# Modulation tiles in halves: two rooms in one buffer of a fused transformer block

## The chip, the cores and the metric

The kernel runs on all 8 cores of one Trainium2 chip. Every core runs the same program on its own inputs. The metric is device time in microseconds, from start to end of one execution, of the slowest core. Each core has TensorE (matmuls, PE in the profile; its weight loads are PEld), VectorE (DVE), ScalarE (ACT), GpSimd (POOL) and SyncE (SP, which here issues most DMAs).

## The reference

One layer over 1024 latent tokens and 256 context tokens, width 1024: a half-step SwiGLU FFN (FFN one), a mixing layer of attention and gated linear attention, and a second SwiGLU FFN (FFN two), each between two RMS norms and with shift, scale and gate vectors (modulation) made from a conditioning vector:

```python
m_lat = jnp.split(jax.nn.silu(c) @ w_ada[l] + b_ada[l], N_MOD, axis=-1)
m_ctx = jnp.split((jax.nn.silu(c_ctx) @ w_ada[l] + b_ada[l])[None], N_MOD, axis=-1)
h_lat = ffn_sublayer(h_lat, norm_pre[l, 0], norm_post[l, 0], m_lat[0], m_lat[1], m_lat[2], ffn1_w_in[l], ffn1_w_out[l])
h_ctx = ffn_sublayer(h_ctx, norm_pre[l, 0], norm_post[l, 0], m_ctx[0], m_ctx[1], m_ctx[2], ffn1_w_in[l], ffn1_w_out[l])
# ffn: h = rmsnorm(x, g_pre) * (1 + scale) + shift;  a, b = split(h @ w_in);  y = (silu(a) * b) @ w_out
#      return x + 0.5 * gate * rmsnorm(y, g_post)
```

There are 9 modulation vectors of 1024 elements for the latent stream and 9 for the context (of the latter only the first five are needed). Each is a product of a 1024-vector with a 1024 x 1024 block of `w_ada`.

## The kernel before

FFN one's first product runs in 22 rounds, one per 128 columns of each half of `w_in` in a Strassen-like scheme: even rounds n make the values' part (`silu`), odd rounds the gates' part. A float32 product is made of three matmuls of split operands, high and low part (`split3`). Rounds 0 and 1 are plain; each round from 2 on has seven products of 128 x 512 (`product`, L741) and two context products (`context_product`, L760), in the order 0, 1, context, 2 to 6, context. The order of work on every engine is written out by hand in `first_tensor`, `first_scalar`, `first_vector` and `first_sync`, and engines meet at semaphores. In a round VectorE makes the low parts of eight weight splits (`s_low`, L714), four sums of weights for the next round (`s_sum`), seven additions of product results (`c11`, `u2`, `u4`, `c12`, `u3`, `c22`, `c21`) and in odd rounds also multiplications with the silu values (`times`), differences (`u_turn`), and, behind the round, the context's multiplication (`times_ctx`, L996 to L999). TensorE's first context product of an even round waits for that one; its first context product of an odd round waits for `silu` and `silu_ctx` on ScalarE. ScalarE makes the high parts (`s_high`, L704) into a ring of five, and waits before each until TensorE has read the room's earlier content.

Between these stands the modulation. It has 80 units (`UNITS`, L295): a unit is a 128 x 1024 tile of `w_ada`, multiplied with the conditioning vector and summed along its rows into one column of `mods` (`modulation`, L355: one VectorE instruction of 128 x 1024, and one that reads its accumulator). The tile is loaded by SP into the one buffer `ada_w` (512 KB), and the product is written over it. So the next tile's load waits until the sum before it is done. `UNIT_SLOTS` (L308) gives four places in a round (n, 0) to (n, 3), from (1, 2) on to (21, 2), without (7, 2); `unit(i)` in `first_vector` makes the sum at such a place, and `unit_load(i)` in `first_sync` issues the next unit's load, in SP's order among the stores of results (`u_store`) and the loads of the next weights (`w1_load`: two of 512 KB, released by the round's last `s_low`).

Units 0 to 23 take the context's condition, units 24 to 79 the latent's. `cond_one` holds first the one, then the other: between (7, 1) and (7, 3) SP loads it anew, ScalarE applies silu to it (`cond_latent_again`, called at L963 behind the last `s_high` of round 7 and ahead of those of round 8), and VectorE's unit 24 waits for that. Behind unit 79 the bias is added and the norms' gains are formed (`ada_gains`).

Of the kernel before, what the change touches and what calls it, by code (L numbers as in the profile page):

```python
# [21 lines left out]
P = 128  # L22
# [47 lines left out]
def build(nc, x_t, cond, cond_cols, w_shift, w_ada, b_ada, pre, post, f1_in, f1_out, f2_in, f2_out, w_ks, w_tm, w_ow,  # L70
          rope_wa, consts_d, mask_d, gnorm_d, w_qb, w_kvb, w_out, out):
    with ExitStack() as ctx:
# [20 lines left out]
        mods = put("mods", [P, 9, DK, 2], F32)  # L93
        bada_sb = put("bada_sb", [P, 9, DK, 2], F32)
# [194 lines left out]
        ada_in = sem("ada_in")  # L289
# [19 lines left out]
        UNIT_AT = {x: n for n, x in enumerate(UNIT_SLOTS[:len(UNITS)])}  # L309

        def ada_load(sp, n):
            if n == 0:
                sp.wait_ge(b_lo_s, B_LOWS)
            sp.wait_ge(ada_mul, ADA_A + n)
            if n == UNITS_C:
                sp.dma_start(cond_one[:, :], cond[0].partition_broadcast(P)).then_inc(cond_in, 16)
            sp.dma_start(ada_w[:, :], w_ada[UNITS[n][0] - DK]).then_inc(ada_in, 16)
# [54 lines left out]
        def ada_unit(dve, n):  # L372
            t, c = UNITS[n]
            m, k = divmod(t, DK)
            if n == UNITS_C:
                dve.wait_ge(cond_silu, 6)
            dve.wait_ge(ada_in, 16 * (n + 1))
            modulation(dve, mods[:, m, k, c:c + 1], ada_w[:, :], cond_one[:, :], ada_w[:, :])
            if n == len(UNITS) - 1:
                dve.wait_ge(ada_mul, ADA_A + n + 1)  # L380
# [597 lines left out]
        def first_vector(dve):  # L978
# [69 lines left out]
            def unit_one(i):  # L1048
                ada_unit(dve, UNIT_AT[1, i])

# [21 lines left out]
            for n in range(2, H):  # L1072
                value = n % 2 == 0

                def unit(i):
                    if (n, i) in UNIT_AT:
                        ada_unit(dve, UNIT_AT[n, i])

# [12 lines left out]
                c11(n)  # L1091
                s_low(dve, n, 5)
                s_low(dve, n, 6)
                unit(1)
                s_low(dve, n, 7)
                if n + 1 < H:
# [3 lines left out]
                unit(2)  # L1100
                u2(n)
                u4(n)
                c12(n)
                if n + 1 < H:
                    s_low(dve, n + 1, 1)
# [4 lines left out]
                unit(3)  # L1110
                if n + 1 < H:
                    s_low(dve, n + 1, 2)
                if not value:
# [13 lines left out]
        def first_sync(sp):  # L1127
            w1_load(sp, 2)
            ada_load(sp, 0)
            for n in range(1, H):  # L1130
                gate = n % 2 == 1

                def unit_load(i):
                    if (n, i) in UNIT_AT and UNIT_AT[n, i] + 1 < len(UNITS):
                        ada_load(sp, UNIT_AT[n, i] + 1)

# [7 lines left out]
                unit_load(1)  # L1144
                if n + 2 < H:
                    w1_load(sp, n + 2)
                if gate:
# [1806 lines left out]
```

## Time and profile before

Three executions took 1347.22, 1346.32 and 1352.5 us: the median is 1347.22 us. The profile is of one execution, of its slowest core; its own time isn't listed apart from these.

| | us |
|---|---|
| median of 3 | 1347.22 |
| lowest, highest | 1346.32, 1352.5 |
| profiled execution: span of its slowest core (1) | 1350.0 |
| spans of the other cores | 1328.5 to 1348.5 |
| TensorE busy | 1260.4 (93%) |
| VectorE busy | 917.2 (68%) |
| ScalarE busy | 545.0 (40%) |
| GpSimd busy | 249.1 (18%) |

FFN one's first product, with the modulation's units, lies between about 80 and 647 us of the span. All times inside an execution are counted from the span's start. Matmuls are pipelined, so TensorE's busy time is not time at its peak, but its gaps are gaps. "Idle before" in brackets is the time in which an engine did nothing just before an instruction, and the arrow names what ended it. The granted clock is the share of its full speed that TensorE was given, as a mean over the stretch.

### The profile page before, as it was taken

Reading aid. Unit: us, or ns where it says so; the run is one execution under the profiler, and the core shown is the slowest. Engines: PE = TensorE matmul, PEld = TensorE weight load, DVE = VectorE, ACT = ScalarE, POOL = GpSimd, SP = SyncE. Lnnn points to the kernel's source line nnn. Section 1 sums busy time; section 2 is a strip of 40 time slices with the busy share of each in tenths; the row PEclk is TensorE's granted clock in tenths of the full one; section 3 lists DMA queues with packets and bytes.
Section 4 is the critical chain, followed back from the end, with each engine's and each line's share of the span. In section 5 each row is a group of like instructions: output and inputs, shape, how many; then the busy total and the mean of one; then the engine's idle time right before and its main releaser. Section 6 shows DMA issues by size and latency. Waiting matters only on the chain.

```text
span 1350.0 us, 17118 instructions; the slowest of 8 cores (1328.5 to 1350.0 us)
## 1 busy us (share of the span) xinstructions
PE 1260.4 (93%) x6326; PEld 1033.1 (77%) x6326; DVE 917.2 (68%) x1360; ACT 545.0 (40%) x842; POOL 249.1 (18%) x358
## 2 busy tenths in 40 slices
PE   7799799999999999999999959999989999996996
PEld 2378688888888888888788847799678787575885
DVE  2867588878788887887766517887773343447884
ACT  3463222322222322323464316364562334346673
POOL 0035334434233333434100100000002100000000
PEclk9889899999999999999999989999999999997998
DMA  9523666766666676666797777476430000247891
GB/s 285 161 86 109 219 219 205 228 200 199 212 208 219 218 223 185 221 219 192 235 313 239 179 74 254 164 247 214 160 102 21 1 17 1 105 176 280 286 340 44
DMA packets 98101, 245.04 MB, mean 182 GB/s; under 512 B 15585, under 2 KB 29281, under 8 KB 95073
## 3 DMA queue, kind: packets, MB, share of 16 engines
q1 hardware_dynamic: 90274, 220.86, 51.5%
q0 software_dynamic: 7744, 23.08, 5.6%
q8 instruction: 51, 0.84, 0.3%
q14 instruction: 32, 0.26, 0.1%
HBM read 205.87 MB, written 38.03 MB: 181 GB/s over the span
## 4 chain that ended last, share of the span: by engine, by line
PE 65%; DVE 14%; DMA 12%; issue 5%; ACT 4%; SPq 0%; DVEq 0%; ACTq 0%
PE bank L61 19%; PE bank L63 18%; PE bank L62 18%; DMA ada_w<-in_w_ada 7%; DVE ada_w L356 2%; DVE u_f L980 2%; DMA yw_raw<-in_f_out 2%; PE bank L612 1%; DVE s_lo L717 1%; PE bank L1977 1%; DMA x<-in_x_t 1%; DMA yu_raw<-u_op 1%; PE bank L462 1%; DMA shift_w<-in_w_shift 1%; DVE v L994 1%
## 5 line engine op out<-in xcount | busy, mean ns | idle before, releaser
L61 PE MATMUL bank<-b_hi,s_hi 128*128 128x512 f32 x624 | 248.9, 399 | 9.1 <-DVE s_lo L717 5.2
L62 PE MATMUL bank<-b_lo,s_hi 128*128 128x512 f32 x624 | 244.6, 392 | 0.0
L63 PE MATMUL bank<-b_hi,s_lo 128*128 128x512 f32 x624 | 244.0, 391 | 0.0
L61 PEld LDWEIGHTS bank<-b_hi,s_hi 128*128 128x128 f32 x624 | 118.2, 189 | 35.1 <-DVE s_lo L717 5.6
L61 PE MATMUL bank<-yu_hi,yw_hi 128*128 128x512 f32 x308 | 122.0, 396 | 20.7 <-DVE yu_lo L1273 18.6
L63 PEld LDWEIGHTS bank<-b_hi,s_lo 128*128 128x128 f32 x624 | 117.9, 189 | 25.2
L62 PEld LDWEIGHTS bank<-b_lo,s_hi 128*128 128x128 f32 x624 | 118.2, 189 | 24.0 <-issue 1.7
L356 DVE CUSTOM_DVE_ANT_0 ada_w<-ada_w,cond_context 128x1024 f32<-128x1024 f32 x80 | 100.8, 1260 | 40.4 <-DMA ada_w<-in_w_ada 40.0
L63 PE MATMUL bank<-yu_hi,yw_lo 128*128 128x512 f32 x308 | 121.1, 393 | 0.0
L62 PE MATMUL bank<-yu_lo,yw_hi 128*128 128x512 f32 x308 | 120.8, 392 | 0.0
L61 PE MATMUL bank<-bc_hi,s_hi 128*128 128x256 f32 x352 | 103.7, 295 | 10.7 <-DVE v L999 5.9
L1270 DVE TENSOR_TENSOR yw_lo<-yw_raw,yw_hi 128x512 fp32r<-128x512 f32 x77 | 55.7, 724 | 77.0 <-ACT yw_hi L1258 76.5
L882 POOL DMA_DIRECT2D w2s<-in_f_out x88 | 62.2, 711 | 223.5 <-DMA w_s<-w2s 146.2
L62 PE MATMUL bank<-bc_lo,s_hi 128*128 128x256 f32 x352 | 102.9, 292 | 0.0
L63 PE MATMUL bank<-bc_hi,s_lo 128*128 128x256 f32 x352 | 102.8, 292 | 0.0
L712 ACT ACTIVATE s_hi<-w_raw 128x512 fp32r<-128x512 f32 x88 | 54.6, 628 | 97.7 <-PE bank L63 97.7
L712 ACT ACTIVATE s_hi<-comb 128x512 fp32r<-128x512 f32 x80 | 48.0, 625 | 109.9 <-PE bank L63 109.8
L717 DVE TENSOR_TENSOR s_lo<-comb,s_hi 128x512 fp32r<-128x512 f32 x80 | 55.4, 713 | 47.4 <-ACT s_hi L712 47.3
L1258 ACT ACTIVATE yw_hi<-yw_raw 128x512 fp32r<-128x512 f32 x77 | 48.6, 631 | 91.1 <-DMA yw_raw<-in_f_out 62.9
L61 PEld LDWEIGHTS bank<-yu_hi,yw_hi 128*128 128x128 f32 x308 | 58.6, 190 | 34.8 <-issue 17.6
L61 PEld LDWEIGHTS bank<-bc_hi,s_hi 128*128 128x128 f32 x352 | 70.9, 201 | 15.5 <-DVE v L999 8.1
L2384 DVE TENSOR_TENSOR g_lo<-g_raw,g_hi 128x2048 fp32r<-128x2048 f32 (+1 forms) x44 | 74.6, 1751 | 1.2 <-ACT g_hi L2093 1.1
(323 smaller groups left out, 2763.5 us busy)
## 6 DMA issues: line engine op xcount, KB each, us to landing
ada_w<-in_w_ada SPq DMA_DIRECT2D x80, 512.0 KB, 4.4
w_raw<-in_f_in SPq DMA_DIRECT2D x44, 512.0 KB, 6.2
g_raw<-in_f_in SPq DMA_DIRECT2D x11, 2048.0 KB, 13.5
yu_raw<-u_op SPq DMA_DIRECT2D x77, 256.0 KB, 4.4
w2s<-in_f_out POOLq DMA_DIRECT2D x88, 128.0 KB, 4.4
w_s<-w2s POOLq DMA_DIRECT2D x44, 256.0 KB, 3.3
u_op<-v SPq DMA_DIRECT2D x44, 256.0 KB, 4.9
yw_raw<-w_s SPq DMA_DIRECT2D x44, 256.0 KB, 3.5
```

Of the source, the lines that this page charges most:

```text
L61: pe.matmul(acc, w[0], x[0], start=start, stop=False)
L62: pe.matmul(acc, w[0], x[1], start=False, stop=False)
L63: return pe.matmul(acc, w[1], x[0], start=False, stop=stop)
L356: dve.tensor_tensor_reduce(out=junk, in0=w, in1=by, scale=1.0, scalar=0.0, op0=ALU.mult, op1=ALU.add, accum_out=out).then_inc(ada_mul, 1)
L462: pe.matmul(bank[:, norm_bank(q, n), 0:w], ones[:, :], norm_sq(q, n, k)[:, 0:w], start=(k == 0), stop=(k == DK - 1)).then_inc(q.stat, 1)
L712: act.activation(s_hi[g % RING][:, :, :], s_source(n, e), ACT.Copy).then_inc(s_hi_s, 1)
L717: dve.tensor_tensor(s_lo[g % RING][:, :, :], s_source(n, e), s_hi[g % RING][:, :, :].bitcast(F32), ALU.subtract)\
L882: pool.dma_start(w2s[:, a], f1_out[2 * p + a].rearrange("p (h m) -> p h m", h=2)[:, :, x * P:(x + 1) * P])\
L980: dve.tensor_tensor(out, a, bank[:, b], ALU.add).then_inc(u_s, 1)
L1258: act.activation(yw_hi[t][:, :], yw_raw[t][:, :], ACT.Copy).then_inc(s_hi_s, 1)
L1270: dve.tensor_tensor(yw_lo[t][:, :], yw_raw[t][:, :], yw_hi[t][:, :].bitcast(F32), ALU.subtract)\
L2384: return dve.tensor_tensor(dst, src, hi.bitcast(F32), ALU.subtract)
```

## The change

Each unit becomes two halves of 512 elements per row. The buffer's first 512 columns are the room of the even halves, the last 512 that of the odd ones. A half's load (256 KB) waits for the sum of the half two before it, and the rooms have a semaphore each. A round has eight places (n, 0) to (n, 7) instead of four. Odd halves sum into a second tile, `mods_late`, which is added to the bias before it is added to `mods`. The reload of `cond_one` gets a function of its own and is issued where SP comes to half 47, at place (7, 3).

```diff
         mods = put("mods", [P, 9, DK, 2], F32)
+        mods_late = put("mods_late", [P, 9, DK, 2], F32)
...
-        ada_in = sem("ada_in")
+        ada_in = [sem(f"ada_in{i}") for i in range(2)]
...
-        UNIT_AT = {x: n for n, x in enumerate(UNIT_SLOTS[:len(UNITS)])}
-
-        def ada_load(sp, n):
-            if n == 0:
+        HALF_SLOTS = [(n, 2 * i + half) for n, i in UNIT_SLOTS[:len(UNITS)] for half in range(2)]
+        HALF_AT = {x: n for n, x in enumerate(HALF_SLOTS)}
+        HALF = D // 2
+
+        def half_cols(x):
+            return slice(x % 2 * HALF, (x % 2 + 1) * HALF)
+
+        def ada_load(sp, x):
+            if x == 0:
                 sp.wait_ge(b_lo_s, B_LOWS)
-            sp.wait_ge(ada_mul, ADA_A + n)
-            if n == UNITS_C:
-                sp.dma_start(cond_one[:, :], cond[0].partition_broadcast(P)).then_inc(cond_in, 16)
-            sp.dma_start(ada_w[:, :], w_ada[UNITS[n][0] - DK]).then_inc(ada_in, 16)
+            if x >= 2:
+                sp.wait_ge(ada_mul, ADA_A + x - 1)
+            sp.dma_start(ada_w[:, half_cols(x)], w_ada[UNITS[x // 2][0] - DK, :, half_cols(x)]).then_inc(ada_in[x % 2], 16)
+
+        def cond_latent_load(sp):
+            sp.wait_ge(ada_mul, ADA_A + 2 * UNITS_C)
+            sp.dma_start(cond_one[:, :], cond[0].partition_broadcast(P)).then_inc(cond_in, 16)
...
-        def ada_unit(dve, n):
+        def ada_half(dve, x):
+            n = x // 2
             t, c = UNITS[n]
             m, k = divmod(t, DK)
-            if n == UNITS_C:
+            if x == 2 * UNITS_C:
                 dve.wait_ge(cond_silu, 6)
-            dve.wait_ge(ada_in, 16 * (n + 1))
-            modulation(dve, mods[:, m, k, c:c + 1], ada_w[:, :], cond_one[:, :], ada_w[:, :])
-            if n == len(UNITS) - 1:
-                dve.wait_ge(ada_mul, ADA_A + n + 1)
+            dve.wait_ge(ada_in[x % 2], 16 * (n + 1))
+            w = ada_w[:, half_cols(x)]
+            modulation(dve, (mods, mods_late)[x % 2][:, m, k, c:c + 1], w, cond_one[:, half_cols(x)], w)
+            if x == 2 * len(UNITS) - 1:
+                dve.wait_ge(ada_mul, ADA_A + x + 1)
+                link(dve, "dve", dve.tensor_tensor(bada_sb[:, 2:5], bada_sb[:, 2:5], mods_late[:, 2:5], ALU.add))
+                link(dve, "dve", dve.tensor_tensor(bada_sb[:, 5:9, :, 0:1], bada_sb[:, 5:9, :, 0:1],
+                                                   mods_late[:, 5:9, :, 0:1], ALU.add))
                 ada_gains(dve, 2, 5, slice(0, 2), (1,), (0,))
...
                 c11(n)
+                unit(1)
                 s_low(dve, n, 5)
                 s_low(dve, n, 6)
-                unit(1)
+                unit(2)
                 s_low(dve, n, 7)
+                unit(3)
                 if n + 1 < H:
                     for i in range(4):
                         s_sum(dve, n + 1, i)
                     s_low(dve, n + 1, 0)
-                unit(2)
+                unit(4)
                 u2(n)
                 u4(n)
                 c12(n)
+                unit(5)
                 if n + 1 < H:
                     s_low(dve, n + 1, 1)
...
                 u3(n)
                 c22(n)
-                unit(3)
+                unit(6)
                 if n + 1 < H:
                     s_low(dve, n + 1, 2)
+                unit(7)
...
-                def unit_load(i):
-                    if (n, i) in UNIT_AT and UNIT_AT[n, i] + 1 < len(UNITS):
-                        ada_load(sp, UNIT_AT[n, i] + 1)
+                def unit_load(*parts):
+                    for j in parts:
+                        x = HALF_AT.get((n, j), len(HALF_SLOTS))
+                        if x == 2 * UNITS_C - 1:
+                            cond_latent_load(sp)
+                        if x + 2 < len(HALF_SLOTS):
+                            ada_load(sp, x + 2)
...
-                unit_load(1)
+                unit_load(1, 2)
                 if n + 2 < H:
                     w1_load(sp, n + 2)
+                unit_load(3)
...
-                unit_load(2)
+                unit_load(4, 5)
...
-                unit_load(3)
+                unit_load(6, 7)
```

At the start of round 2 the two units of round 1 are made as four halves in a row, followed by (2, 0). Before round 1 SP issues the loads of halves 0 and 1.

## Rows read from the trace of the kernel before

**Rows 1.** The cores: span and mean granted clock of TensorE.
```profile
core 1: 1350.0 us, clock 0.970
```
**Rows 2.** The page's chain of waits that ended last, by line, share of the span.
```profile
PE bank L61 19%; PE bank L63 18%; PE bank L62 18%; DMA ada_w<-in_w_ada 7%; DVE ada_w L356 2%; DVE u_f L980 2%; DMA yw_raw<-in_f_out 2%; PE bank L612 1%; DVE s_lo L717 1%; PE bank L1977 1%; DMA x<-in_x_t 1%; DMA yu_raw<-u_op 1%; PE bank L462 1%; DMA shift_w<-in_w_shift 1%; DVE v L994 1%
```
**Rows 3.** Windows, 130 to 640: PE, PEld, DVE, ACT, POOL busy, clock, DMA share, GB/s.
```profile
130.00:640.00 510.00, 496.73 (x2591) 428.32 (x2590) 406.06 (x629) 139.68 (x239) 190.32 (x274) 0.98 0.66 210
```
**Rows 4.** Timeline of TensorE: start, duration, instruction, idle before it and releaser.
```profile
147.81 0.80 PE L61 MATMUL bank<-b_hi,s_hi 128*128 128x512 f32 x1 [5.20 <-DVE s_lo L717]
166.63 0.39 PE L61 MATMUL bank<-bc_hi,s_hi 128*128 128x256 f32 x1 [2.15 <-ACT v L924]
295.84 0.39 PE L61 MATMUL bank<-bc_hi,s_hi 128*128 128x256 f32 x1 [2.37 <-DVE v L999]
397.71 0.39 PE L61 MATMUL bank<-bc_hi,s_hi 128*128 128x256 f32 x1 [0.73 <-DVE v L999]
549.36 0.58 PE L61 MATMUL bank<-bc_hi,s_hi 128*128 128x256 f32 x1 [2.33 <-DVE v L999]
```
**Rows 5.** Windows behind four of these gaps; the clock stands third from last.
```profile
145.00:155.00 10.00, 7.19 (x20) 5.79 (x21) 6.68 (x11) 3.24 (x6) 3.19 (x6) 0.66 0.66 190
165.00:175.00 10.00, 8.37 (x42) 7.69 (x43) 6.57 (x10) 4.43 (x8) 2.90 (x5) 0.83 0.52 158
295.00:305.00 10.00, 9.16 (x45) 8.33 (x46) 6.45 (x11) 3.54 (x6) 1.85 (x3) 0.83 0.76 246
545.00:555.00 10.00, 7.67 (x39) 6.76 (x39) 8.05 (x13) 2.67 (x5) 4.75 (x7) 0.83 0.74 228
```
**Rows 6.** Timeline of VectorE, round 2, second and third of three units.
```profile
137.05 1.23 DVE L356 CUSTOM_DVE_ANT_0 ada_w<-ada_w,cond_context 128x1024 f32<-128x1024 f32 x1 [4.77 <-DMA ada_w<-in_w_ada]
143.42 1.23 DVE L356 CUSTOM_DVE_ANT_0 ada_w<-ada_w,cond_context 128x1024 f32<-128x1024 f32 x1 [5.13 <-DMA ada_w<-in_w_ada]
```
**Rows 7.** Waits of VectorE, 80 to 660: us in total, times, longest.
```profile
DVE ada_w L356 <- DMA ada_w<-in_w_ada: 40.0, 28, 5.1
```
**Rows 8.** Timeline of VectorE in rounds 9, 11 and 17.
```profile
326.10 0.69 DVE L717 TENSOR_TENSOR s_lo<-comb,s_hi 128x512 fp32r<-128x512 f32 x1 [2.05 <-ACT s_hi L712]
...
345.38 0.68 DVE L999 TENSOR_TENSOR v<-v,bank 128x512 f32<-128x512 f32 x1
...
375.78 0.69 DVE L717 TENSOR_TENSOR s_lo<-comb,s_hi 128x512 fp32r<-128x512 f32 x1 [0.80 <-ACT s_hi L712]
...
379.19 1.23 DVE L356 CUSTOM_DVE_ANT_0 ada_w<-ada_w,cond_context 128x1024 f32<-128x1024 f32 x1 [1.85 <-DMA ada_w<-in_w_ada]
...
529.83 1.23 DVE L356 CUSTOM_DVE_ANT_0 ada_w<-ada_w,cond_context 128x1024 f32<-128x1024 f32 x1 [2.71 <-DMA ada_w<-in_w_ada]
```
**Rows 9.** Round 7: SP's, ScalarE's and VectorE's timeline; landing of its two `w_raw` loads.
```profile
275.00 0.33 SPq L316 DMA_DIRECT2D cond_context<-in_cond  x1
...
275.86 1.79 SPq L683 DMA_DIRECT2D w_raw<-in_f_in  x2
...
280.80 1.06 ACT L370 ACTIVATE cond_context<-cond_context 128x1024 f32<-128x1024 f32 x1 [5.82 <-DMA cond_context<-in_cond]
...
282.41 0.69 DVE L717 TENSOR_TENSOR s_lo<-w_raw,s_hi 128x512 fp32r<-128x512 f32 x1 [3.52 <-ACT s_hi L712]
...
DMA to landing us min/median/max: 8.2/8.6/9.1
```
**Rows 10.** Timeline of VectorE, the last unit, in round 21.
```profile
635.81 1.23 DVE L356 CUSTOM_DVE_ANT_0 ada_w<-ada_w,cond_context 128x1024 f32<-128x1024 f32 x1 [2.97 <-DMA ada_w<-in_w_ada]
```
**Rows 11.** The page's DMA issues: count, KB each, median us from issue to landing.
```profile
ada_w<-in_w_ada SPq DMA_DIRECT2D x80, 512.0 KB, 4.4
w_raw<-in_f_in SPq DMA_DIRECT2D x44, 512.0 KB, 6.2
...
yu_raw<-u_op SPq DMA_DIRECT2D x77, 256.0 KB, 4.4
...
yw_raw<-w_s SPq DMA_DIRECT2D x44, 256.0 KB, 3.5
```

More of the change, by code:

```diff
@@ L1048, in unit_one @@
             def unit_one(i):
-                ada_unit(dve, UNIT_AT[1, i])
+                for j in (2 * i, 2 * i + 1):
+                    ada_half(dve, HALF_AT[1, j])
             t_sum(dve, 3)
@@ L1073, in first_vector, with unit @@
                 value = n % 2 == 0
-                def unit(i):
-                    if (n, i) in UNIT_AT:
-                        ada_unit(dve, UNIT_AT[n, i])
+                def unit(j):
+                    if (n, j) in HALF_AT:
+                        ada_half(dve, HALF_AT[n, j])
                 if value:
@@ L1129, in first_sync @@
             ada_load(sp, 0)
+            ada_load(sp, 1)
             for n in range(1, H):
                 gate = n % 2 == 1
-                def unit_load(i):
-                    if (n, i) in UNIT_AT and UNIT_AT[n, i] + 1 < len(UNITS):
-                        ada_load(sp, UNIT_AT[n, i] + 1)
+                def unit_load(*parts):
[5 more added lines that the diff above has]
+                            ada_load(sp, x + 2)
                 if n == H - 1:
@@ L1726, in second_sync @@
                 if kind == "rope":
-                    sp.wait_ge(ada_mul, ADA_A + len(UNITS))
+                    sp.wait_ge(ada_mul, ADA_A + len(HALF_SLOTS))
                     sp.dma_start(rope[:, :], rope_wa).then_inc(rope_in, 16)
```

## The prediction

> **What bounds the kernel now.** I read the cores first: core 1 is the slowest, 1350.0 us [rows 1], so the time is what core 1 does. Its execution took at least its span; of the three times only 1352.5 us exceeds that, so if it is one of them, 2.5 us lie around the span. The median, 1347.22 us, is another, shorter execution. I work out a difference on core 1 and carry it to the median unscaled.
>
> The chain of waits blames loads of `ada_w` for 7% of the span [rows 2], some 94 us, and the waits show VectorE idle on them for 40.0 us [rows 7]. Neither is time that can be won: from 130 to 640 us TensorE is busy 496.7 of 510.0 us while VectorE works 406.1 [rows 3]. C and D, the same place four rounds apart, lie 101.9 us from each other [rows 4]: a round is 25.5 us of matmuls almost without a gap, and most of VectorE's waits fall where it is ahead. What can be won is TensorE's idle time, so I listed its gaps: A 5.20 us (147.81), B 2.15 (166.63), C 2.37 (295.84), D 0.73 (397.71), E 2.33 (549.36) [rows 4]. A to E are 12.8 us. After a gap the granted clock is at the lower of its levels for a while: 0.66 over the ten microseconds from 145 costs 0.34 x 10 = 3.4 us, and 0.83 behind each of B, C and E costs 1.7 [rows 5]; D I give none. With that A to E are worth 12.8 + 3.4 + 3 x 1.7 = 21.3 us: the most that the change could give back.
>
> **The change, part by part.**
> *More instructions.* 80 sums of 1024 elements (1.23 us each [rows 6]) become 160 of 512. A row of 512 elements for VectorE is 0.69 us [rows 8], so two are 0.15 us more than one; each also brings another 0.08 us read of the accumulator. These durations overlap: successive starts are less than a duration apart. So a unit gains at least 0.08 and at most 0.23 us; I take 0.15, 0.6 us a round. In even rounds slack hides it. In odd rounds it doesn't quite, see below. At the end stand two more small additions of at most 48 elements, less than the 0.69 us of 512 each; I take 0.2.
>
> *Start, A and B.* In round 2 three units stand together: VectorE starts the last two at 137.05 and 143.42, after waits of 4.77 and 5.13 us for their loads [rows 6], so the first near 137.05 - 4.77 - 1.2 = 131.1. Now the sequence is five halves. h0 and h1 are loaded beforehand and end about 131.8 and 132.4; h2's load starts at 131.8 and h3's at 132.5. For a load of 256 KB I have medians of 3.5 and 4.4 us, for 512 KB of `ada_w` also 4.4 [rows 11]; I take 4.0, bounds 3.2 and 5.6. So h2 ends at 136.5, h4's load starts then, and h4 ends at 141.1 instead of 144.6. A shrinks from 5.2 to 1.7, and its slow clock by about 2.4 us. TensorE arrives at B some 6 us earlier. But VectorE doesn't: from h4 to the last sum of the round it runs from load to load. h7's load leaves behind h5 (143) and the stores of round 1 and lands, with 5 us, about 148.3; then the halves are summed, `w1_load` (two of 512 KB) goes out, and **h9's load now stands behind these two**, where the old third unit's load stood ahead of them. The median of the pair is 6.2 us from issue to landing [rows 11], its second some 7, an estimate between that and 9.1 [rows 9], so h9 starts about 157 and h11, whose load waits for h9, about 162, ahead of `c21`. Through `silu` and `silu_ctx` on ScalarE TensorE's context product starts at 165 instead of 166.6. B then is a gap of over 6 us with a clock loss like A's, 3.4 instead of 1.7. Together A and B: start 1.6 us earlier, less 1.7 of clock, nothing; with loads of 3.2 us each of the five chained ones starts 0.8 us sooner, 4 in all. I take -1.0, bounds -5 and +2.
>
> *C, the reload of the condition.* In round 7 `cond_one` is loaded anew. Now SP issues it at 275.00, one ada load follows, and `w1_load` behind them at 275.86. ScalarE waits for it in order: `cond_latent_again` runs at 280.80 after 5.82 us idle, then `s_high` of round 8, which VectorE's `s_low` at 282.41 has waited 3.52 us for [rows 9]. From there VectorE works without a break until `times_ctx`, for which TensorE waits until 295.84 (C). So this load sets C one for one. After the change it waits for half 47, which stands behind `s_low(7, 7)`, and SP has issued `w1_load` before it. `s_low` 7 is released by TensorE and stays, and with it `w1_load` at 275.86; the half behind that split ends about 276.3, the issue is near 276.6, 1.6 us later. Ahead of it are 1 MB of `w_raw`. The pair of `w_raw` that today has 1 MB ahead of it needed 8.2 and 9.1 us to land [rows 9]; with 8.2 the condition lands at 284.8 instead of 280.8: +4.0. Bounds: +1.6 if the queue costs nothing, +4.9 with 9.1 us. C becomes a gap of 6.4 us, and its slow clock that of A (3.4) instead of 1.7: +1.7. Sum +5.7, bounds +1.6 and +6.6.
>
> *Odd rounds.* TensorE needs `times_ctx` a fixed time after the split `s_low(n, 5)` starts, since that split is released by TensorE's own context product. In round 11 the split starts at 375.78 [rows 8] and TensorE was ready at 397.71 - 0.73 = 396.98: 21.2 us. In round 9, practically without waits, VectorE goes from 326.10 to the start of `times_ctx` at 345.38, plus 0.68: 19.96 us [rows 8]. The slack is 1.2 us; D and E are the rounds (11 and 17) where load waits of 1.85 and 2.71 us exceeded it [rows 8]. Three units lie in this stretch, so it gets 0.45 us longer. Half 1 moves into the idle time ahead of it (2.05 and 0.80 us before the splits of these rounds), but half 3's load leaves only after half 1, that is after `c11` instead of before, with some 4 us until it is wanted: its lateness is that of today's unit 1, less what the smaller size gives. Half 5 has its load behind `w1_load`: landing about 10.5 us after the split, wanted at about 10.5, so 0 to 1 us. D and E stay within 0.5 us and two other rounds may show gaps of a few tenths: +1.0, bounds -4.8 (D, E and E's clock gone) and +8 (0.9 us in each of nine rounds).
>
> The Trainium skill (DMA: Bandwidth & Descriptors, Anatomy of one DMA) puts a DMA at about 2.0 us plus its bytes at 436 GB/s. By it a half would land in 2.6 us against 3.2 for a whole, an estimate: two chained halves cost 2.0 us more than one whole, and only overlap pays. This trace has 256 KB loads no faster than 3.5 us, which agrees in kind. The sum does without it.
>
> *End.* In round 21 the last unit waits 2.97 us for its load [rows 10]; as half 4 it is ready about 2.4 us sooner, and half 5 with two additions more comes after `c12`. I count 2.4 saved against 0.6 (half 5), 1.0 (the gains, an estimate) and 0.4 that move behind the product's sums: -0.4, bounds -2.4 and +1. SP's queue: the stores of u and the y loads keep their places; each waits already for a later event of VectorE than the halves ahead of it.
>
> Sum: -1.0 + 5.7 + 1.0 - 0.4 = **+5.3 us**: 1355.3 us for core 1's span, and 1347.2 + 5.3 = 1352.5 for the median.
>
> **Rivals.**
> *R1, the two rooms do what they are there for (faster).* Halves land in 3.2 us or less and overlap, A, B, D and E go with their clock losses: 21.3 - 4.1 (C with its clock stays) = 17.2 us won, less 5.7 at C: -11.5, 1335.7. For it: VectorE's 28 waits all sit behind a load that starts only when the room is free. Against: halves of one slot pair are wanted back to back, the loads of 256 KB are not much shorter than those of 512, and h9 and its like queue behind `w1_load`.
> *R2, odd rounds turn VectorE-bound (slower).* Half 5 lands late each time. From a total addition of 1.2 us, the slack, every microsecond is TensorE's. With 0.45 us of work, 1 us for half 5 and 1 us for half 3, 1.25 us in each of nine rounds are lost, and clock after the larger ones: +11 there, with C +16: 1363. For it: D and E show the slack being exceeded. Against: the idle time ahead of the split takes half 1.
> *R3, the reload is hidden (same).* The condition's load passes the `w_raw` pair or DMA engines are free: C +2, the rest nets -1: 1348. Against: from issue to landing everything in this place took 5.8 to 9.1 us.
>
> **How the numbers follow.** The forecast has 0.50 (own range 1346 to 1359), R1 0.18, R2 0.18, R3 0.14. The range leaves some 0.2 outside: 1339 to 1364. Faster or slower means by over 0.5%, 6.7 us, about what a measurement of this kernel can tell from no change: below 1340.5 or above 1353.9. R1 gives 0.16 faster; R2 0.18 and two fifths of the forecast 0.20 slower; the rest, 0.46, is the same.
>
> **What would show it.** C: ScalarE's wait for the condition grows from 5.8 to 8 or more, the gap at the context product of round 8 to 5 to 7 us, on every core by the same amount. A under 3 us, B over 4. Sums of halves x160 near 0.69 us. VectorE's wait for `ada_w` down from 40.0 to 25 to 35 us, much of it at halves 3, 5 and 7. Other rounds: gaps under 1 us. I am wrong if B closes together with A, if the reload lands before the `w_raw` pair, or if odd rounds show a gap each.

## The result and the profile after

The change makes the kernel slower: the ratio to the kernel before is 1.0085, with a 95% interval of 1.0062 to 1.0107, some 11.5 us. Of twelve executions each, three of before and one of after fell in a slower state, which both kernels show, and are left out, as everywhere below; the medians of the rest are 1351.38 and 1362.05 us. The forecast was +5.3 us, from a kernel before of 1347.2 us, the median of three executions, to 1352.5 us with a range of 1339 to 1364 us. So the time lies in the range, but the difference is what is to be judged: its side was right, its size less than half. The profiled execution took 1357.3 us, the shortest of the twelve, with spans from 1342.2 us (core 6) to 1355.5 us (core 7). Core 1, for which the forecast was worked out, is no longer the slowest: 1344.5 us, where it had 1350.0.

VectorE's waits in FFN one, core 7 of the kernel after (us in total, times, longest); the line of before is in [rows 7]:

```profile
DVE s_lo L731 <- ACT s_hi L726: 53.1, 46, 7.9
DVE ada_w L365 <- DMA ada_w<-in_w_ada: 42.9, 31, 4.0
```

The two rooms did not take the waits for tiles away: 42.9 us against 40.0 (37.8 against 36.8 on the mean of the cores). The longest became shorter (4.0 against 5.1), their number went from 28 to 31, and the longest wait for a split of ScalarE is 7.9 us, where core 1 before had 3.5 [rows 9]. The page's groups of the sums and its DMA issues after, to be held against [rows 6] and [rows 11]:

```profile
L365 DVE CUSTOM_DVE_ANT_0 ada_w<-ada_w,cond_context 128x512 f32<-128x512 f32 x160 | 115.1, 720 | 43.2 <-DMA ada_w<-in_w_ada 42.9
...
ada_w<-in_w_ada SPq DMA_DIRECT2D x160, 256.0 KB, 3.7
w_raw<-in_f_in SPq DMA_DIRECT2D x44, 512.0 KB, 6.5
```

Half the bytes land in 3.7 us instead of 4.4, not in half the time. The Trainium skill (DMA: Bandwidth & Descriptors, Anatomy of one DMA) says of DMAs that GpSimd issues that each costs a fixed part and one by its bytes; by its figures 256 KB less are 0.6 us less, an estimate. These loads are issued by SP, and their rows show 0.7.

TensorE's gaps on core 7 after, as in [rows 4] (start, duration, instruction, idle before and releaser), five of its thirteen:

```profile
144.20 0.50 PE L61 MATMUL bank<-b_hi,s_hi 128*128 128x512 f32 x1 [1.77 <-DVE s_lo L731]
...
164.72 0.39 PE L61 MATMUL bank<-bc_hi,s_hi 128*128 128x256 f32 x1 [1.86 <-ACT v L938]
...
299.87 0.58 PE L61 MATMUL bank<-bc_hi,s_hi 128*128 128x256 f32 x1 [5.77 <-DVE v L1013]
...
353.68 0.39 PE L61 MATMUL bank<-bc_hi,s_hi 128*128 128x256 f32 x1 [1.30 <-DVE v L1013]
...
505.38 0.39 PE L61 MATMUL bank<-bc_hi,s_hi 128*128 128x256 f32 x1 [0.93 <-DVE v L1013]
```

A (144) is shorter, B (two more gaps stand just ahead of it) is not, C (300) has grown to 5.77 us, and context products of further even rounds now have gaps. The window in which C ends, where the clock stands third from last, against 0.83 in [rows 5]; its first five microseconds are the gap itself:

```profile
295.00:305.00 10.00, 5.13 (x24) 5.13 (x25) 8.27 (x17) 1.75 (x3) 1.47 (x3) 0.69 0.85 248
```

What makes C, on SP and ScalarE in round 7, core 7 after, against [rows 9]:

```profile
274.63 0.80 SPq L697 DMA_DIRECT2D w_raw<-in_f_in  x2
276.42 0.33 SPq L326 DMA_DIRECT2D cond_context<-in_cond  x1
...
285.35 1.06 ACT L379 ACTIVATE cond_context<-cond_context 128x1024 f32<-128x1024 f32 x1 [11.48 <-DMA cond_context<-in_cond]
```

The reload goes out behind the two loads of weights and is used 8.9 us after its issue, where it was 5.8 on core 1; ScalarE stands still for 11.48 us. On core 1 after, the core of the forecast, it is used 7.4 us after its issue and C is shorter:

```profile
275.57 0.43 SPq L326 DMA_DIRECT2D cond_context<-in_cond  x1
...
282.94 1.06 ACT L379 ACTIVATE cond_context<-cond_context 128x1024 f32<-128x1024 f32 x1 [8.96 <-DMA cond_context<-in_cond]
...
297.45 0.58 PE L61 MATMUL bank<-bc_hi,s_hi 128*128 128x256 f32 x1 [4.99 <-DVE v L1013]
```

Single cores differ, so the comparisons below use the mean over the eight cores of each profiled execution. From TensorE's timeline I took the gaps by place (B runs from the end of A to 180 us, C stands for all gaps from 270 to 310), from windows of 10 us the time lost to the lower clock (one minus the granted clock, times ten, from 130 to 640 us), and the moment of the first matmul of FFN one's second product, "end of the stage". All in us, and each row is one execution:

```
kernel              gaps: A    B    180-270  C    later  clock  end of stage
before                   4.3  2.0   1.2     1.5   1.3    5.2    640.8
after                    2.3  4.0   2.0     5.8   2.8    6.4    649.1
e1 reload late           4.0  2.2   1.5     4.9   0.9    6.2    644.0
e2 reload first          2.3  4.8   1.4     3.8   3.5    7.3    649.3
e3 pairs                 3.4  1.6   1.1     2.7   1.1    4.7    640.3
e4 half 3 early          2.3  4.3   3.0     5.1   1.3    6.4    649.7
e5 pairs, half 3 late    3.3  3.0   6.4     2.3  18.7   18.1    676.6
e6 pairs, half 1 late    2.6  3.9   2.7     3.5   2.6    5.3    647.1
e7 pairs, 5 and 7 late   3.4  1.8   1.3     2.6   0.7    4.6    640.2
e8 silu later            4.4  2.0   1.2     0.0   0.6    5.4    638.6
e9 half 1 early          3.3  2.5   1.7     5.6   2.6    6.0    647.6
e10 unit 0 late          1.2  6.2   4.8     3.1   8.6    9.6    661.5
e11 pairs, silu later    2.9  2.6   1.1     0.0   0.9    3.7    637.0
e12 sums in halves       4.3  2.1   1.4     2.2   2.0    5.5    643.1
e13 step 3 first         2.0  3.6   1.3     3.8   1.3    3.1    641.8
e14 e7, reload late      3.2  2.8   0.6     6.5   0.4    7.0    646.0
e15 pairs, from round 2  0.0  0.6   1.2     0.2   1.1    1.9    629.9
e16 from round 2         0.0  1.1   1.0     0.2   1.6    3.8    632.5
```

Before to after the stage ends 8.3 us later, and the table's parts give 7.8 of it: gaps 6.6, clock 1.2. Behind the stage the mean core takes 698.1 us after and 699.3 before, so nothing is lost there in these two executions. One execution against another is rough there: in the sixteen of the experiments that stretch, which hardly any edit touches, took 698.9 to 706.0 us.

### The profile page after: what moved, and what is told of

The parts are those of the page before. It is cut to its first block, busy times and chain, and to the rows that moved or that the text cites. A ratio compares the mean times of both kernels' runs of the same rounds, so it can differ in the third digit from the quotient of the medians.

```text
span 1355.5 us, 17359 instructions; the slowest of 8 cores (1342.2 to 1355.5 us)
## 1 busy us (share of the span) xinstructions
PE 1260.2 (93%) x6326; PEld 1031.2 (76%) x6326; DVE 924.1 (68%) x1522; ACT 544.3 (40%) x842; POOL 244.3 (18%) x358
## 4 chain that ended last, share of the span: by engine, by line
PE 63%; DVE 15%; DMA 12%; issue 5%; ACT 4%; SPq 1%; DVEq 0%; ACTq 0%
PE bank L61 18%; PE bank L62 17%; PE bank L63 17%; DMA ada_w<-in_w_ada 8%; DVE ada_w L365 2%; DVE u_f L994 2%; DVE s_lo L731 2%; PE bank L626 1%; DMA yw_raw<-in_f_out 1%; DMA x<-in_x_t 1%; PE bank L2002 1%; DVE v L1008 1%; PE bank L476 1%; DMA shift_w<-in_w_shift 1%; DVE comb L716 1%
## 5 line engine op out<-in xcount | busy, mean ns | idle before, releaser
L365 DVE CUSTOM_DVE_ANT_0 ada_w<-ada_w,cond_context 128x512 f32<-128x512 f32 x160 | 115.1, 720 | 43.2 <-DMA ada_w<-in_w_ada 42.9
L61 PE MATMUL bank<-yu_hi,yw_hi 128*128 128x512 f32 x308 | 122.5, 398 | 21.3 <-DVE yu_lo L1298 18.8
L731 DVE TENSOR_TENSOR s_lo<-w_raw,s_hi 128x512 fp32r<-128x512 f32 x88 | 64.2, 733 | 19.8 <-ACT s_hi L726 19.8
```

Source lines behind the costliest of these rows:

```text
L61: pe.matmul(acc, w[0], x[0], start=start, stop=False)
L365: dve.tensor_tensor_reduce(out=junk, in0=w, in1=by, scale=1.0, scalar=0.0, op0=ALU.mult, op1=ALU.add, accum_out=out).then_inc(ada_mul, 1)
L731: dve.tensor_tensor(s_lo[g % RING][:, :, :], s_source(n, e), s_hi[g % RING][:, :, :].bitcast(F32), ALU.subtract)\
```

## The experiments

All ratios are to the kernel before, with 95% intervals. They were measured in four series (e1 to e4, e5 to e8, e9 to e12, e13 to e16), each with its own executions of the kernel before; a difference between two ratios is uncertain by some 0.002 to 0.004. "Theory one" and "theory two" are the two outcomes told apart ahead of each run.

**e1: the reload alone.** The kernel before with SP's order changed in round 7, where the reload and unit 24's tile behind it now go out after the weights.

```diff
-                unit_load(1)
+                if n != 7:
+                    unit_load(1)
                 if n + 2 < H:
                     w1_load(sp, n + 2)
+                if n == 7:
+                    unit_load(1)
```

> The kernel before, with one thing of the change alone: in round 7 SP issues the two loads of the next weights ahead of the reload of the condition and of unit 24's tile. Theory one (the reload behind the weights is the largest part of the loss): the reload lands 3.5 to 4.5 us later, the gap C at the context product of round 8 grows from 1.5 to 2.4 us on the slower cores to 5.5 to 6.5 us, and the time goes up by 4 to 6 us (ratio 1.003 to 1.0045). Theory two (the loss is in the odd rounds, where halves queue behind the weights and sums got longer): C may grow but the time goes up by less than 2 us, because later slack takes it up.

1.0030 (1.0012 to 1.0048). ScalarE on core 0, the slowest:

```profile
286.37 1.06 ACT L370 ACTIVATE cond_context<-cond_context 128x1024 f32<-128x1024 f32 x1 [10.06 <-DMA cond_context<-in_cond]
```

C is 5.76 us on this core and 4.9 on the mean, against 5.8 in the change: the edit alone makes most of the change's C. Theory one holds for the reload, and its price is 0.3%, a third of the loss, not nearly all of it.

**e2: the reload put ahead again in the change.**

```diff
-                        if x == 2 * UNITS_C - 1:
-                            cond_latent_load(sp)
...
+                if n == 7:
+                    cond_latent_load(sp)
                 if n + 2 < H:
                     w1_load(sp, n + 2)
                 unit_load(3)
```

> The changed kernel with the reload of the condition issued in round 7 ahead of the two weight loads (SP waits there for half 47). Theory one: C falls from 4.7 to 6.0 us to 2.5 to 4 us, since the issue is still 1.6 us later than before the change but nothing stands ahead of it; 3 to 4 us are won against the changed kernel, the ratio to the kernel before goes from 1.0085 to 1.005 to 1.006. Theory two: the ratio stays above 1.007 and gaps of 0.3 to 1.5 us in the odd rounds stay as they are.

1.0068 (1.0045 to 1.0091). C falls from 5.8 to 3.8 as expected, the rest stays, later gaps with 3.5 us among it. The interval overlaps that of the change, so the gain of 0.0017 is not resolved; what is: most of the loss is elsewhere.

**e3: rooms alone.** The change's two rooms and halves, but both halves of a unit at the old place, on VectorE and on SP.

```diff
                 unit(0)
+                unit(1)
...
                 c11(n)
-                unit(1)
...
                 unit(2)
+                unit(3)
                 s_low(dve, n, 7)
-                unit(3)
...
                 unit(4)
+                unit(5)
...
                 c12(n)
-                unit(5)
...
                 unit(6)
+                unit(7)
...
-                unit(7)
```

> The changed kernel's two rooms and halves, but both halves of a unit summed at the old four places of a round, and their loads issued at SP's old places, the reload among them. Only rooms and number of instructions differ from the kernel before. Theory one: C is back at 1 to 2.5 us, no half's load stands behind the weights more than before; A shrinks to 2 to 3.5 us; the time is that of the kernel before, ratio 0.997 to 1.002. Theory two in its form that the longer sums in the tight odd rounds cost by themselves: small gaps at context products of even rounds stay, ratio 1.003 to 1.006.

1.0001 (0.9985 to 1.0016): no loss, theory one. So rooms and number of instructions together are neutral, and the loss of the change is in its places, SP's steps with them. VectorE's wait for tiles on its core 4 is

```profile
DVE ada_w L365 <- DMA ada_w<-in_w_ada: 27.0, 27, 3.3
```

13 us less than on core 1 before (13.5 on the mean of the cores), and the time is the same. So most of these waits were no time of the kernel. Not all: e3 also adds 5.6 us of work to VectorE, and e12 below prices that at up to 4.7 us without the second room.

**e4: half 3 early.** In the change, `unit(3)` ahead of `s_low(dve, n, 7)`, and its SP step ahead of the weights.

```diff
-                s_low(dve, n, 7)
                 unit(3)
+                s_low(dve, n, 7)
...
-                unit_load(1, 2)
+                unit_load(1, 2, 3)
                 if n + 2 < H:
                     w1_load(sp, n + 2)
-                unit_load(3)
```

> The changed kernel with half (n, 3) summed ahead of the last split of its round instead of behind it, and SP's step for it, the reload of the condition with it, ahead of the two weight loads. So neither the reload nor half 5's load stands behind the weights. The half waits for its load 0.5 to 1.5 us sooner in the round, ahead of a split that TensorE needs. Theory one: C falls to 2 to 3 us and half 5's waits go, the ratio falls from 1.0085 to 1.001 to 1.004. Theory two in its form that half 3's short time from load to sum is what costs: waits for half 3 grow to 1 to 2 us in each odd round and now delay the last split, ratio above 1.006.

1.0077 (1.0058 to 1.0096): theory one fails here. Half 5 waits no more and the later gaps fall to 1.3 us. But half 3 waits 2.19 us on the mean of the even rounds (1.49 in the change) and 0.74 in the odd ones (0.13), now ahead of a split. Its load leaves only after half 1; e6 tests that place alone.

**e5, e6, e7: the change's places one by one, on top of e3.**

```diff
# e5 (round 7 left as in e3)
-                unit(3)
                 s_low(dve, n, 7)
+                unit(3)        # SP: unit_load(3) behind w1_load
# e6
-                unit(1)
...
                 c11(n)
+                unit(1)        # SP: unit_load(1) behind u_store(sp, n - 1, 4)
# e7
-                unit(5)
...
                 c12(n)
+                unit(5)
...
-                unit(7)
                 if n + 1 < H:
                     s_low(dve, n + 1, 2)
+                unit(7)
```

> The kernel of e3 (both rooms, halves in pairs at the old places, ratio 1.000) with one place moved as in the change: half (n, 3) is summed behind the last split of the round, and SP's step for it stands behind the two weight loads; in round 7 it stays, so the reload isn't touched. Theory one (half 5's load behind the weights costs): VectorE waits 0.5 to 1.5 us at half 5 in each round, B grows by 1.5 to 3 us and odd rounds show gaps of 0.3 to 1.5 us; ratio 1.003 to 1.005. Theory two (it is the halves standing apart that costs, wherever their loads stand): ratio under 1.002.

> The kernel of e3 with one other place moved as in the change: half (n, 1) is summed behind c11 instead of ahead of it, its SP step behind the context's stores. Theory one (only what queues behind the weights costs): the half falls into idle time ahead of the split, ratio 0.999 to 1.002. Theory two (half 3's load is released too late when half 1 is): 0.5 to 1.5 us of waiting at half 3 in each round ahead of the last split, which TensorE needs and which releases the weight loads; gaps in odd rounds, ratio 1.002 to 1.005.

> The kernel of e3 with halves (n, 5) and (n, 7) moved as in the change: behind c12 and behind the third split of the next round, their SP steps unchanged beside halves 4 and 6, so SP waits there for the later half. Theory one: ratio 0.999 to 1.002, since their loads are wanted late. Theory two (halves apart cost, since half 7's load leaves later and is wanted just ahead of c21): B grows by 1 to 2 us and odd rounds get gaps, ratio 1.002 to 1.005.

e5: 1.0289 (1.0258 to 1.0321), some six times the upper end of what was expected. Half 5, whose load stands behind the weights, is wanted right behind half 4 here, and waits in nearly every round: 2.4 us on the mean of the even and 2.5 of the odd ones. Two of these waits on core 5:

```profile
426.49 0.69 DVE L365 CUSTOM_DVE_ANT_0 ada_w<-ada_w,cond_context 128x512 f32<-128x512 f32 x1 [1.79 <-DMA ada_w<-in_w_ada]
450.83 0.69 DVE L365 CUSTOM_DVE_ANT_0 ada_w<-ada_w,cond_context 128x512 f32<-128x512 f32 x1 [1.78 <-DMA ada_w<-in_w_ada]
```

Every odd round from 3 to 19 ends in a gap of TensorE then, on all eight cores (1.1 to 5.2 us, 3.0 on the mean, released by `times_ctx`), even rounds end in next to none, and the slow clock comes on top (18.1 us). In the change half 5 is wanted later, behind `c12`, waits 0.3 us, and the loss is smaller.

e6: 1.0067 (1.0050 to 1.0084), theory two, above its range. Half 3 waits 2.05 us in even rounds and 0.72 in odd ones (0.19 and 0.09 in e3), on core 0 for instance

```profile
410.42 0.69 DVE L365 CUSTOM_DVE_ANT_0 ada_w<-ada_w,cond_context 128x512 f32<-128x512 f32 x1 [2.12 <-DMA ada_w<-in_w_ada]
```

e7: 1.0013 (0.9996 to 1.0029), theory one. Halves 5 and 7 apart cost nothing that can be measured.

**e8: silu of the reload later**, in the kernel before.

```diff
-        UNIT_SLOTS = [(1, 2), (1, 3)] + [... if (n, i) != (7, 2)]
+        UNIT_SLOTS = [(1, 2), (1, 3)] + [... if (n, i) not in ((7, 2), (7, 3))]
...
-                if n == 7:
-                    cond_latent_again(act)
                 if n + 1 < H:
                     s_high(act, n + 1, 0)
...
                     s_high(act, n + 1, 2)
+                if n == 7:
+                    cond_latent_again(act)
```

> The kernel before with ScalarE's silu of the reloaded condition moved behind the three first weight splits of round 8, and the place (7, 3) left empty, so that unit 24 comes at (8, 0) and the last unit at (21, 3). The reload's landing then holds up nobody in round 7. Theory one (the reload sets gap C): C goes to zero on all cores, where it was 0.5 to 2.5 us, and with the gap its slow clock; ratio 0.997 to 0.999. Theory two (C comes from the odd round's own work): C stays above 1 us on the slower cores, ratio 1.000.

C is zero on all eight cores. The edit also takes one sum (1.15 us) out of round 7, so it does not show by itself that the reload set the whole of C (1.5 us on the mean); together with e1, where only SP's order changed and C grew by 3.4 us, it is the likely reading. The ratio is 0.9990 (0.9975 to 1.0005), not resolved from none. The gap at the end of the stage grew to 2.8 to 5.1 us.

**e9: half 1 early.** In the change, `unit(1)` right behind `unit(0)`, and `unit_load(0, 1)`.

> The changed kernel with one place put back: half (n, 1) is summed right behind half (n, 0), ahead of u_low and c11, and SP's step for it with it. Half 3's load then leaves 0.7 to 2.5 us sooner. Theory one, as it stands after e6 (half 1's place sets when half 3's load leaves, and this is the larger part of the loss beside the reload): the mean wait at half 3 in even rounds falls from 1.5 us to under 0.5, B falls from 4.0 to about 2 us on the mean of the cores, C stays near 5.5; ratio 1.003 to 1.005. Theory two (half 3's place behind the last split is the larger part, as it leaves the idle time ahead of that split unused and puts half 5's load behind the weights): gaps in rounds 9 to 21 stay near 3 us in sum, the ratio stays at 1.006 to 1.009.

1.0073 (1.0045 to 1.0101), theory two. The wait at half 3 is gone (1.49 to 0.02 us in even rounds), B is down from 4.0 to 2.5, as theory one had it. The time is not: half 5 waits 0.68 us instead of 0.32 in even rounds, and C and the later gaps stay. Half 1 costs much where half 3 stands ahead of the split (e6), and little where it stands behind it.

**e10: a late release in the kernel before.**

```diff
-                unit(0)
                 if value:
                     u_low(dve, n - 1)
                 c11(n)
+                unit(0)        # SP: unit_load(0) behind u_store(sp, n - 1, 4)
```

> The kernel before, whole tiles in one room, with place (n, 0) moved behind c11 (and its step on SP behind the context's stores). No instruction or load is added; only the moment at which the room comes free, and with it unit 1's load, is later by u_low and c11: 0.7 to 1.6 us in even rounds, 1.4 us in odd ones. Theory one (what counts is how long before its use a load is released): the mean wait at unit (n, 1) in even rounds rises from 1.0 to 2 to 2.5 us and from 0.3 to 1 us in odd ones; ratio 1.004 to 1.01. Theory two (these waits lie in slack): ratio under 1.002.

1.0156 (1.0124 to 1.0187), theory one, above its range. No instruction, no load and no byte more: unit 0's sum stands behind `u_low` and `c11`, and unit 1's load leaves that much later (in even rounds behind one more store, too). Its wait rises to 2.39 us in even and 2.03 in odd rounds, from 1.01 and 0.29. One of them on core 5, the slowest:

```profile
420.31 1.22 DVE L356 CUSTOM_DVE_ANT_0 ada_w<-ada_w,cond_context 128x1024 f32<-128x1024 f32 x1 [2.42 <-DMA ada_w<-in_w_ada]
```

**e11: e3 with e8's edit.**

> The kernel of e3 (two rooms, halves in pairs at the old places) with e8's edit: silu of the reloaded condition behind the first three splits of round 8, place (7, 2) and (7, 3) of the old counting left empty. e3 has 1.000 with a mean C of 2.7 us and A of 3.4; this takes C away. If the gaps add up: ratio 0.996 to 0.998, the fastest so far. If the last unit's later place at the stage's end takes it back, as e8's end gap suggests (3.6 to 5.1 us on four cores where before had 2.1 to 2.9): 0.998 to 1.000.

0.9987 (0.9971 to 1.0003). C is gone, the gap at the stage's end grew to 3.9 us on the mean (2.5 in e3), and the interval still holds 1.

**e12: the sums alone.** The kernel before, one load of 512 KB, two sums.

```diff
-            modulation(dve, mods[:, m, k, c:c + 1], ada_w[:, :], cond_one[:, :], ada_w[:, :])
+            for out, cols in ((mods, slice(0, D // 2)), (mods_late, slice(D // 2, D))):
+                w = ada_w[:, cols]
+                modulation(dve, out[:, m, k, c:c + 1], w, cond_one[:, cols], w)
```

> The kernel before with its loads of 512 KB in one room, but each tile summed by two instructions of 512 columns one behind the other, the second into a tile of its own that is added at the end. This measures the extra instructions alone. The trace of the change shows a half and its accumulator read take 0.61 us from start to start, against 1.14 for the whole: 0.07 us more per unit, 6 us of VectorE in all. Theory one: slack takes nearly all of it, ratio 0.999 to 1.001. Theory two (odd rounds have no room for it): ratio 1.002 to 1.004.

1.0035 (1.0018 to 1.0053), theory two. 80 times 0.07, or 5.6 us more on VectorE cost 4.7 us of the kernel: C and the later gaps, those of the odd rounds' ends, grow by 0.7 us each. e3 has the same sums and no loss, so its rooms give that back: 0.0034, from two series.

**e13 and e14: what is left.**

```diff
# e13: the change, SP's order only
-                unit_load(1, 2)
+                unit_load(1, 2, 3)
                 if n + 2 < H:
                     w1_load(sp, n + 2)
-                unit_load(3)
# e14: e7, the reload behind the weights
-                        if x == 2 * UNITS_C - 1:
-                            cond_latent_load(sp)
...
                     w1_load(sp, n + 2)
+                if n == 7:
+                    cond_latent_load(sp)
```

> The changed kernel, VectorE's order untouched, with SP's step for half (n, 3), which issues half 5's load and in round 7 the reload, ahead of the weight loads in every round; e2 (1.0068) had this for the reload in round 7 alone. If half 5's load behind the weights is what costs: waits at half 5 (0.32 us even, 0.21 odd on the mean) go to zero, gaps in rounds 9 to 21 fall from 3.5 to about 1.5 us, ratio 1.003 to 1.005. If the idle time ahead of the last split, left unused, is what costs: the weights' loads go out 0.6 to 2 us later, the gaps stay near 3 us, ratio 1.006 to 1.009.

> The kernel of e7 with the reload of the condition behind the two weight loads in round 7. It has the rooms, the number of instructions, the places of halves 5 and 7 and the late reload of the change, and differs from it in the places of halves 1 and 3 alone. If the parts add up, 1.0013 and 0.0030: ratio 1.003 to 1.006 and C near 5.5 us, and halves 1 and 3 account for the remaining 0.004 of the change. If they don't add up, since e9 (half 1 put back, 1.0073) lost little: ratio 1.007 to 1.009.

e13: 1.0025 (1.0003 to 1.0046). One step of SP's order takes back 0.006 of the change's 0.0085, with an uncertainty of 0.003. Against e2 (1.0068), which has the reload ahead of the weights too, it moves half 5's load alone: 0.0043. In their profiled executions the stage ends 7.5 us earlier in e13 than in e2, with gaps 3.8 and a clock loss 4.2 us smaller. Half 5 waits no more (0.32 and 0.21 us to zero), later gaps are 1.3 us as before, C is 3.8. VectorE's order, half 3 behind the split included, is the change's.

e14: 1.0037 (1.0007 to 1.0066). That fits the sum of the parts 1.0013 and 1.0030, though the interval is wide, and C is 6.5 us. e14 differs from the change in the places of halves 1 and 3 alone, half 5's load with them: the 0.0048 between the two belongs there.

**e15 and e16: no units in round 1.** A stood behind chained loads, C behind the reload in an odd round. Without the two units of round 1, unit 24 falls on (8, 0) and all 80 places are used. e15 is this on e3, e16 on the kernel before:

```diff
-        UNIT_SLOTS = [(1, 2), (1, 3)] + [(n, i) for n in range(2, FJ) for i in range(4) if (n, i) != (7, 2)]
+        UNIT_SLOTS = [(n, i) for n in range(2, FJ) for i in range(4)]
...
                 p1(n)
+                if n == 8:
+                    cond_latent_again(act)
...
-                if n == 7:
-                    cond_latent_again(act)
...
-                    unit_one(2)
-                    unit_one(3)
```

> The kernel of e3 (two rooms, pairs at the old places) without units in round 1: all 80 places of rounds 2 to 21 are taken, none is left out, unit 24 falls on (8, 0), and ScalarE's silu of the reloaded condition stands in round 8 behind p1. The three units in a row at the start of round 2 become one, and the reload has from (7, 3) to (8, 0). Gap A goes to under 1 us, B to under 1.5, C to under 1.5; the end gap grows by 1 to 3 us, since the last unit and the gains move one place down. Gaps and slow clock on the mean of the cores fall from 15.5 to about 7 us: ratio 0.993 to 0.997. If the end of the stage takes it back: 0.998 to 1.000.

> The same edit on the kernel before, whole tiles in one room: no units in round 1, silu in round 8 behind p1. If the gain is in the places and not in the rooms: A under 1 us, B under 2, C under 2, ratio 0.993 to 0.998, within 0.002 of e15. If one room isn't enough for 80 places in 20 rounds, waits at the odd rounds' second units make gaps and it stays at 0.999 to 1.002.

e15: 0.9933 (0.9920 to 0.9946). e16: 0.9931 (0.9914 to 0.9948). Both beat both kernels, with one room as with two, though the stage's end gap grew to 3.4 and 4.0 us. ScalarE in e16, core 1, waits 0.30 us for the reload, and TensorE from 120 to 200 us has one gap, where [rows 4] have two of 5.20 and 2.15:

```profile
284.62 1.06 ACT L370 ACTIVATE cond_context<-cond_context 128x1024 f32<-128x1024 f32 x1 [0.30 <-DMA cond_context<-in_cond]
...
157.32 0.38 PE L61 MATMUL bank<-bc_hi,s_hi 128*128 128x256 f32 x1 [0.98 <-ACT v L924]
```

## Why the prediction was right in kind and wrong in size

*What bounds the kernel.* Right in the main: 13 us of VectorE's waits went in e3, and at most some 4.7 us of time came with them, taken up by the longer sums. What was missed is that the ceiling of 21.3 us was read from the slowest core of one execution. On the mean of the cores gaps and clock together are 15.5 us. Core 1's gaps behind 310 us, D and E, are 3.1 us; on the mean such gaps are 1.3. The forecast left D and E standing. After, core 1 has 1.6 us there and full clock behind it, and its stage ends at 646.5 us, where it was 647.1: no loss at all on that core. The loss shows on the mean of the cores and on the slowest, so the terms are held against the mean from here on.

*Start, A and B* (-1.0). Right in sum. A fell by 2.0 us and B rose by 2.0 on the mean, and the clock loss from 130 to 200 us went from 4.0 to 3.2: -0.8. On core 7 A is the forecast's 1.7 (1.77). B stayed under the 6 us named, in several smaller gaps.

*C* (+5.7). The mechanism was right: the reload is issued later and stands behind the weights, and C grows about as much as ScalarE's wait. That wait went from 5.3 to 9.9 us on the mean of the cores: +4.6, forecast +4.0. On core 1 it grew by 3.1 us, with use at 282.94 (forecast 284.8) and a gap of 4.99 (6.4); core 7 comes closer, with 285.35 and 5.77, but the forecast was not for it. Nor was the growth the same on every core: 2.6 to 5.2 us. On the mean of the cores the gaps at C grew by 4.3 us and the clock loss behind them from 0.4 to 3.2: 7.1 us, 1.4 more than forecast. Alone it costs 0.3%, about 4 us, as e1 shows.

*Odd rounds* (+1.0). **This is the step that failed.** The term "half 5 has its load behind `w1_load` ... so 0 to 1 us" was put at next to nothing. The wait itself was sized right, 0.2 to 0.3 us on the mean; its price was not. Gaps at the ends of odd rounds without C rose by 2.3 us on the mean of the cores (0.8 of it before 270 us), and core 7 has one in seven of the nine odd rounds from 3 to 19, C counted, where core 1 before had four: the sign named for being wrong, a gap in each odd round, nearly came out. e13 says what SP's order with this load costs: 0.0060. Less the reload's 0.0030 (e1) that is 0.0030, and against e2 it is 0.0043: some 4 to 6 us, where I had 1.0 for all of the odd rounds. With an uncertainty of 0.003 this split is rough, and the two profiled executions show less of it, as the clock loss behind 330 us fell by 0.8 us there. How a wait of 0.3 us turns into that much is not shown. e5 shows the same load without its cover: 2.9%.

*More instructions.* I had their cost at 0.08 to 0.23 us per unit, and took 0.15; it is 0.07. But "in odd rounds it doesn't quite" was put too low for one room: e12 measures 4.7 us for 5.6 us of added work. With two rooms, in e3, no loss is left.

*Even rounds.* I counted their waits as slack and named none at half 3. They grew there most, from 1.01 us at unit 1 before to 1.49 at half 3 after. e9 shows that in the change this wait costs little (0.0012, not resolved). e6 and e10 change the waits of even and odd rounds together, so they don't say what an even round's wait alone is worth. The gaps of e5 bear on it: half 5 waits as long in even rounds as in odd ones there, and all gaps behind 180 us but two of 0.2 us stand at the ends of odd rounds. So even rounds have the slack for 2.4 us; whether their lateness reaches into the odd round behind them is not shown.

*VectorE's waits for tiles* were to fall from 40.0 to 25 to 35 us; they are 42.9.

*End of the stage* (-0.4). The gap there is 2.4 us in both kernels on the mean. Within the bounds, but the 0.4 saved does not show.

My sum was 5.3 us, the profiled executions show 8.3 on the mean core, and the timed runs 11.5. The last 3 us are in no trace: the profiled execution of after is the shortest of its twelve, and behind the stage the shortest of all eighteen. What makes the others longer stays open. Of the rivals, R2 had the right place (odd rounds, from half 5) with 11 us instead of some 4 to 6. Of R1, A did shrink (and E on core 1), but B grew by as much as A lost. R3 was refuted: on core 7 the reload, issued last, is used 2.6 us after the second load of weights has landed (282.7 us), and e1 prices it.

## What to carry to other kernels

A second room helps only if each room's load is released early enough before its use. With one room, moving the sum that frees it behind two short steps (`u_low` and `c11`) cost 1.6% (e10). In a hand-written queue, list for every moved step what it now stands behind: one step of SP's order was worth some 0.6% here. Most waits of an engine that is ahead aren't time; find the rounds in which its slack is smallest (here 1.2 us of 25), and take work and long waits out of those. And don't read what can be won from one slow core of one execution: gaps that this core has and the others lack may be gone without a change.

## What the runs showed of the hardware

A load of half the bytes landed in 3.7 instead of 4.4 us on the median. A TensorE gap of 2.37 us cost 1.7 us of clock behind it on core 1 before (0.83 over ten microseconds); behind one of 2.51 us on core 2 after, the granted clock stayed at 1.00 from 190 to 210 us. Behind 5.8 us on core 7 after, it was 0.72 from 300 to 310 us. In e5, with a gap of 1 to 5 us every second round, the lower clock cost 18.1 us of the 510 from 130 to 640, against 5.2 before; it adds half to the price of the gaps, which went from 10.3 to 33.7 us.
